# Four modulation tiles of each group on TensorE, and a reordered opening stage

**Profile.** One profiled execution on the slowest core, in us unless ns is written; L12 is line 12 of the kernel. 1 busy time (PEld: TensorE's weight loads), 2 busy tenths in 40 slices (PEclk: granted clock), 3 DMA queues, 4 the chain that ended last, 5 costly groups with the idle time before them and its releaser, 6 DMA issues. The chain is left out here.

```text
span 4048.0 us, 47898 instructions
## 1 busy us (share of the span) xinstructions
PE 3693.1 (91%) x19883; PEld 2952.1 (73%) x19883; DVE 2423.5 (60%) x3020; ACT 1267.9 (31%) x1349; POOL 230.1 (6%) x385
## 2 busy tenths in 40 slices
PE   7999778999999999999999699787997999899898
PEld 5756457799999999888888578376864776443576
DVE  6855767589776744555555553755545435794464
ACT  3322223334444444343343332212312101100233
POOL 0021010000000000000000000020000211000000
PEclk8899778999999999999999899888998999999899
DMA  9974166366677766666667452203643111554563
GB/s 360 394 241 124 49 247 241 115 210 226 247 255 255 246 237 225 245 238 241 248 233 255 162 192 85 89 6 125 220 170 122 32 43 54 150 152 129 180 240 135
DMA packets 253832, 750.76 MB, mean 185 GB/s; under 512 B 31632, under 2 KB 42980, under 8 KB 217904
## 3 DMA queue, kind: packets, MB, share of 16 engines
q1 hardware_dynamic: 225600, 651.74, 46.4%
q0 software_dynamic: 25552, 89.67, 6.3%
q10 hardware_dynamic: 2464, 6.29, 0.4%
HBM read 692.29 MB, written 54.75 MB: 185 GB/s over the span
## 5 line engine op out<-in xcount | busy, mean ns | idle before, releaser
L2335 DVE TENSOR_TENSOR expert_w_low<-expert_w,expert_w_high 128x2048 fp32r<-128x2048 f32 x256 | 586.7, 2292 | 555.0 <-ACT expert_w_high L2627 554.4
L2627 ACT ACTIVATE expert_w_high<-expert_w 128x2048 fp32r<-128x2048 f32 x256 | 489.5, 1912 | 434.0 <-PE bank L2616 410.5
L2557 PE MATMUL bank<-h_high,expert_w_high 128*128 128x256 f32 x2048 | 583.5, 285 | 8.4 <-DVE expert_w_low L2335 7.4
L2559 PE MATMUL bank<-h_high,expert_w_low 128*128 128x256 f32 x2048 | 580.3, 283 | 0.0
L2558 PE MATMUL bank<-h_low,expert_w_high 128*128 128x256 f32 x2048 | 580.2, 283 | 0.0
L289 DVE TENSOR_TENSOR weights_low<-weights,weights_high 128x1024 fp32r<-128x1024 f32 (+2 forms) x288 | 338.4, 1177 | 342.3 <-ACT weights_high L272 339.3
L272 ACT ACTIVATE weights_high<-weights 128x1024 fp32r<-128x1024 f32 (+2 forms) x288 | 293.8, 1022 | 494.2 <-PE bank L317 404.3
L2557 PEld LDWEIGHTS bank<-h_high,expert_w_high 128*128 128x128 f32 x2048 | 393.9, 192 | 9.3 <-DVE expert_w_low L2335 8.0
L2614 PE MATMUL bank<-expert_w_high,gated_acts_high 128*128 128x512 f32 x1024 | 398.3, 389 | 0.0
L2615 PE MATMUL bank<-expert_w_low,gated_acts_high 128*128 128x512 f32 x1024 | 398.3, 389 | 0.0
L2616 PE MATMUL bank<-expert_w_high,gated_acts_low 128*128 128x512 f32 x1024 | 398.3, 389 | 0.0
(11 more groups left out here) (680 smaller groups left out, 6126.0 us busy)
## 6 DMA issues: line engine op xcount, KB each, us to landing
expert_w<-in_peer_u_dram SPq DMA_DIRECT2D x128, 1024.0 KB, 6.0
expert_w<-in_peer_v_dram SPq DMA_DIRECT2D x128, 1024.0 KB, 4.9
weights<-in_w_in_dram SPq DMA_DIRECT2D x64, 1024.0 KB, 9.7
weights<-in_ada_w_dram SPq DMA_DIRECT2D x88, 512.0 KB, 9.1
weights<-in_w_in_dram SPq DMA_DIRECT2D x64, 512.0 KB, 8.7
weights<-in_w_out_dram SPq DMA_DIRECT2D x32, 1024.0 KB, 14.0
s_gates_w<-in_w_in_dram SPq DMA_DIRECT2D x64, 512.0 KB, 3.7
s_in_w<-in_w_in_dram SPq DMA_DIRECT2D x48, 512.0 KB, 4.1
```

The source lines that it names most:

```text
L2335: dve.tensor_tensor(wl[:, n % RING, :], w_sb[:, n % RING, :], wh[:, n % RING, :], ALU.subtract).then_inc(wl_ready, 1)
L2557: pe.matmul(o, uh[:, b, k, :], acts.h[:, k, :], start=(k == 0), stop=False)
L2559: mm = pe.matmul(o, ul[:, b, k, :], acts.h[:, k, :], start=False, stop=(k == KD - 1))
L2627: act.activation(wh[:, n % RING, :], w_sb[:, n % RING, :], ACT.Copy).then_inc(wh_ready, 1)
```

**Starting point.**

- time, median of 3 runs: 4049.91 us (4041.65 to 4052.2)
- the profiled execution's own time: 4049.91 us
- its span in the profile: 4048.0 us
- mean granted TensorE clock: 0.939
- TensorE busy (PE): 3693.1 us, 91%
- VectorE busy (DVE): 2423.5 us, 60%
- ScalarE busy (ACT): 1267.9 us, 31%
- GpSimd busy (POOL): 230.1 us, 6%

**Reference program.**

```python
def rms_norm(x, w):
    xf = x.astype(jnp.float32)
    y = xf * lax.rsqrt(jnp.mean(xf * xf, axis=-1, keepdims=True) + RMS_EPS)
    return (y * w.astype(jnp.float32)).astype(x.dtype)
...
def first_block(x, c, ada_w, ada_b, norm_mix, norm_ffn, w_in, cmp_pe, cmp_w1, cmp_w2, rel_bias,
...
    cond = jax.nn.silu(c)
    for l in range(DEPTH):
        mod = (cond @ ada_w[l] + ada_b[l])[:, None, :]
        sh1, sc1, g1, sh2, sc2, g2 = jnp.split(mod, 6, axis=-1)
        h = rms_norm(x, norm_mix[l]) * (1.0 + sc1) + sh1
        x = x + g1 * hybrid_mixer(h, w_in[l], cmp_pe[l], cmp_w1[l], cmp_w2[l], rel_bias, attn_out_norm[l],
                                  conv_w[l], conv_b[l], dt_bias[l], a_log[l], d_skip[l], ssm_norm[l], w_out[l])
        h = rms_norm(x, norm_ffn[l]) * (1.0 + sc2) + sh2
        x = x + g2 * peer_ffn(h, peer_wq[l], peer_subkeys[l], peer_u[l], peer_v[l])
    return rms_norm(x, norm_final)
```

**Patch.** Four tiles in each of the first five groups go to TensorE instead of two. The load of `x` is issued by SyncE instead of ScalarE, and ScalarE issues all eight first tiles at once. TensorE turns all three sets of vectors and makes the bucket limits before its first tiles; the first half of the bias products stands ahead of the turn of `x` and the second half behind it, ahead of the reduction of group 0. ScalarE evicts the biases in that order and makes its first four high parts between the two halves. VectorE makes the bucket masks earlier, and each group's gains ahead of the next group's additions instead of behind the first of them.

```diff
--- before.py
+++ after.py
@@ -850,7 +850,7 @@
 
     WIDTH, SLOTS = 1024, 8
     GROUPS = OPEN_GROUPS + MID_GROUPS
-    ON_PE = 2
+    ON_PE = 4
 
     def __init__(self, m, io, st, ctx):
         self.m, self.st, self.w = m, st, io["ada_w"][0]
@@ -1045,6 +1045,8 @@
                           .then_inc(rows_loaded[g], 16)
 
                 load_rows(0)
+                for t in range(TT):
+                    sp.dma_start(st.x[:, t, :], io["x"][0, t * P:(t + 1) * P, :]).then_inc(x_loaded, 16)
                 sp.wait_ge(rows_zero, 1)
                 load_rows(1)
                 load_rows(2)
@@ -1137,47 +1139,44 @@
                 index_masks()
                 vector_columns(0)
                 level_masks()
+                vector_columns(1)
+                vector_columns(2)
                 dve.wait_ge(cond_ready, 1)
 
                 for k in range(ada.ON_PE, KD):
                     ada.add(dve, k)
+                    if k == 5:
+                        bucket_limits()
+                        buckets()
                     if k == 8:
-                        vector_columns(1)
-                        vector_columns(2)
-                    if k == 9:
                         scale_rows()
-                        bucket_limits()
-                    if k == 11:
+                    if k == 10:
                         scaled_rows()
-                    if k == 12:
-                        buckets()
                     if k >= KD - 3:
                         w.make_low(dve, k - (KD - 3))
 
-                low_after = (9, 11, 12, 14, 15)
+                low_after = (9, 11, 13, 14, 15)
                 for g in range(1, OPEN_GROUPS):
                     u0 = (g - 1) * per_group + lead - 1
+                    w.make_low(dve, u0)
+                    gains(g - 1)
                     for k in range(ada.ON_PE, KD):
                         ada.add(dve, g * KD + k)
-                        if k == ada.ON_PE:
-                            w.make_low(dve, u0)
-                            gains(g - 1)
-                        if k in (5, 6):
-                            column_low(2 * (g - 1) + k - 5)
+                        if k in (6, 7):
+                            column_low(2 * (g - 1) + k - 6)
                         if k in low_after:
                             w.make_low(dve, u0 + 1 + low_after.index(k))
                 u = (OPEN_GROUPS - 1) * per_group + lead - 1
-                rest, mid = w.COUNT - u - 1, mid_tiles - ada.ON_PE
+                w.make_low(dve, u)
+                gains(OPEN_GROUPS - 1)
+                u += 1
+                rest, mid = w.COUNT - u, mid_tiles - ada.ON_PE
                 for i in range(mid):
                     ada.add(dve, open_tiles + ada.ON_PE + i)
-                    if i == 0:
-                        w.make_low(dve, u)
-                        gains(OPEN_GROUPS - 1)
-                        u += 1
-                    if i == 3:
+                    if i == 1:
                         column_low(6)
                         column_low(7)
-                    while i > 3 and (w.COUNT - u) * (mid - 4) > (mid - 1 - i) * rest:
+                    while i > 1 and (w.COUNT - u) * (mid - 2) > (mid - 1 - i) * rest:
                         w.make_low(dve, u)
                         u += 1
                 assert u == w.COUNT
@@ -1207,15 +1206,11 @@
                     c0, size = FIRST_COLUMNS[c]
                     act.activation(proj[:, tt, c0:c0 + size], m.banks[first_bank[c][tt]][:, 0:size], ACT.Copy).then_inc(evicted, 1)
 
-                for n in range(ada.SLOTS // 2):
+                for n in range(ada.SLOTS):
                     ada.load(act, n)
-                for t in range(TT):
-                    act.dma_start(st.x[:, t, :], io["x"][0, t * P:(t + 1) * P, :]).then_inc(x_loaded, 16)
                 act.wait_ge(cols_ready, 1)
                 act.activation(st.cond[:, :], st.vec.col("c", 0, KD), ACT.Silu)
                 act.activation(ada.factor[:, 0:KD, 7], st.vec.col("c", 0, KD), ACT.Silu).then_inc(cond_ready, 1)
-                for n in range(ada.SLOTS // 2, ada.SLOTS):
-                    ada.load(act, n)
                 act.wait_ge(x_loaded, 16 * TT)
                 for tt in range(TT):
                     A(act.activation(proj[:, tt, 0:D], st.x[:, tt, :], ACT.Square, accum_out=ms[:, tt:tt + 1]))
@@ -1227,22 +1222,21 @@
                     for i in range(8):
                         bank = bias_ring.get(act)
                         bias_ring.free(act.activation(bias[i // 4][:, i % 4, :], bank[:, :], ACT.Copy))
-                        if r == 0 and i % 2:
-                            w.make_high(act, i // 2)
                     act.drain().then_inc(bias_ready, 1)
 
                 act.wait_ge(mean_ready, 1)
                 act.activation(rms[:, :], ms[:, :], ACT.Sqrt).then_inc(root_ready, 1)
+                bias_rows(0)
                 for j in range(KD // 2):
                     bank = m.to_dve.get(act)
                     m.to_dve.free(act.activation(st.whole[:, 2 * j:2 * j + 2, :], view(bank[:, 0:1], [[T, 2], [1, T]]), ACT.Copy))
-                bias_rows(0)
+                for u in range(lead):
+                    w.make_high(act, u)
+                bias_rows(1)
 
                 u = lead
                 for g in range(OPEN_GROUPS):
                     columns(g)
-                    if g == 0:
-                        bias_rows(1)
                     while u < min((g + 1) * per_group + lead, open_units):
                         w.make_high(act, u)
                         u += 1
@@ -1299,30 +1293,25 @@
                         bias_ring.put(pe.matmul(bank[:, :], view(table[:, h:h + 1], [[0, P]]), onehot[:, :], start=True, stop=True))
 
                 pe.wait_ge(ident_ready, 1)
-                def vector_turn(g):
+                for g in range(3):
                     pe.wait_ge(rows_loaded[g], 16 * (len(Vectors.LISTS[g]) + (g == 2)))
                     bank = m.to_dve.take(pe)
                     m.to_dve.put(pe.transpose(bank[:, 0:P], rows[:, g, :], st.ident[:, :]))
-
-                vector_turn(0)
                 pe.wait_ge(cond_ready, 1)
-                ada.take(pe, 0)
-                vector_turn(1)
-                vector_turn(2)
                 pe.wait_ge(buckets_ready, 1)
                 bank = m.to_dve.take(pe)
                 for i in range(2):
                     mm = pe.matmul(bank[0:BUCKETS + 1, i:i + 1], limit_row[0:1, i, :], st.ones[0:1, :], start=True, stop=True)
                 m.to_dve.put(mm)
+                ada.take(pe, 0)
+                pe.wait_ge(onehot_ready, 1)
+                bias_products(0)
                 pe.wait_ge(scaled_ready, 1)
                 turn_to_columns(pe, m.to_dve, st.ident[:, :], lambda k, tt: proj[:, tt, k * P:(k + 1) * P], KD)
-                pe.wait_ge(onehot_ready, 1)
-                bias_products(0)
+                bias_products(1)
                 ada.reduce(pe, 0)
                 for g in range(1, OPEN_GROUPS):
                     ada.take(pe, g)
-                    if g == 1:
-                        bias_products(1)
                     for u in range((g - 1) * per_group, g * per_group):
                         multiply(u)
                     ada.reduce(pe, g)
```

**Effect.** The edit cost 0.76% of the run time.

The changed kernel takes 4078.2 us (median of 5 runs, 4068.74 to 4086.98) against 4047.04 us of the kernel before: ratio 1.0076, 95% interval 1.0054 to 1.0098. That is 31 us slower, where 6 us were forecast, and above the 4067 us at the top of the stated range.

A forecast was written before the change was run, and what follows sets the result against it. The prediction took TensorE to bound the opening stage, the only part affected: +12 us for added tiles in groups 2 to 4 and -6 us for moved bias products gave +6 us on 4049.9, or 4056 us, between 4042 and 4067.

The forecast's parts named there:

- second term: Between the reduction of group 0 and the first product with w_in: bias products removed, group 1's pair added, counted -6 us.
- That TensorE sets the end of the stage, and VectorE's relief buys nothing: Opening stage: TensorE ends it, so VectorE's loss of ten additions, about 13 us, gains nothing.
- About 4 us for each of groups 2 to 4, +12 us in all: Opening stage, groups 2 to 4: added pair at half clock, near 6.97 us, less the covered 2.75 us h_low wait.
- -6 us for the second half of the bias products: Ahead of the first product: four tiles, at most 14 us, replace 20.9 us; 7 us less, reduction a little later.
- The first loads are reordered, which I count as nothing: Start of the opening stage: the new order of the first loads was given no cost or gain.
- The strongest way to the other side: Opening stage: clock stays up, added pairs +1 us each, group 1 13.5 us earlier; 4039 us; chance of faster 0.12.
- That a difference above 0.3% is unlikely: Whole kernel: effects were put at 0.15 to 0.3%, so over 12 us either way was unlikely.

**Why the prediction was wrong.**

**The main cause.** The opening stage is bound by TensorE, and the two tiles per group that moved from VectorE to it are about 21 of the 30.5 us by which the stage ends later. With four tiles per group and the old order, the stage ended at 247.2 us against 225.8 us, and the kernel took 4068.25 us against 4052.05 us, a ratio of 1.0046 (1.0028 to 1.0064, which is 11 to 26 us). Of the 21.4 us, 1.0 came in group 0, 6.8 in group 1 and 13.5 behind the first product with w_in. The rest, 9 us, is the new order at the start. With x loaded by ScalarE again and the second half of the bias rows in a place of its own, the changed kernel's stage ended at 245.6 instead of 256.3 us, and the kernel took 4066.31 us against 4047.66 us of the kernel before.

The tiles made the kernel slower, but it was the order that the prediction had wrong. For the tiles it had counted 19 us (12 in groups 2 to 4, and 7 in group 1 inside its second term), close to the 21 us measured. For the new order it had counted a gain of 13 us (14 us of bias products gone from one stretch, 1 us for a later reduction), and the order cost 9 us.

Some words below: a take is TensorE's work on the modulation tiles of one group that it was given; the turn of x is its 32 transposes of the scaled rows; the reduction of a group is the 16 matmuls that sum the accumulator behind it.

**That TensorE sets the end of the stage, and VectorE's relief buys nothing: right.** VectorE has ten additions of 1.28 us fewer, and from 72 us to the end of the stage TensorE waits for VectorE 0.3 us in all; the stage still ends 30.5 us later.

**About 4 us for each of groups 2 to 4, +12 us in all: right for groups 3 and 4, 3 us too low for group 2.** The steps between the groups' first products grew from 25.9, 29.0 and 29.7 us to 32.9, 32.7 and 32.9 us, +14 us. The take of a group grew from 3.72, 6.00 and 5.50 us for two tiles to 12.76, 12.08 and 13.12 us for four, and the wait for h_low of 2.6 to 2.75 us behind it is gone, as forecast. The first of the three cost 7 us and not 4: the kernel before had run both tiles of that group at full clock (3.72 us). Changed kernel, busy time by stretch around that take (length, PE, PEld, DVE, ACT, POOL, PEclk, DMA share, GB/s):

```profile
109.00:112.00 3.00, 3.00 (x24) 3.00 (x23) 2.18 (x5) 1.34 (x4) 0.00 (x0) 0.79 1.05 386
112.00:115.00 3.00, 3.00 (x16) 3.00 (x16) 1.05 (x2) 2.00 (x4) 0.00 (x0) 0.50 1.05 388
...
121.00:124.00 3.00, 3.00 (x11) 2.68 (x11) 2.06 (x3) 0.00 (x0) 0.00 (x0) 0.50 0.67 214
124.00:127.00 3.00, 3.00 (x8) 2.31 (x7) 0.53 (x1) 0.00 (x0) 0.00 (x0) 0.50 0.97 342
```

The clock falls to 0.50 within the take and stays there for its whole rest and the first products behind it. TensorE is busy in every one of these microseconds, so this is not a wait. Four tiles would cost 7.44 us at full clock (twice 3.72); so by an estimate the 38 us of these three takes hold about 16 us of half clock.

**-6 us for the second half of the bias products, which leaves the stretch between the reduction of group 0 and the first product with w_in: wrong, and this is the step that failed.** It took the second half of the bias products (14.0 us) out of the stretch, put the added pair of group 1 in, and took the reduction at the head of the stretch to come "a little later". It was worked out from that stretch alone. The stretch did shrink, from 24.3 us (49.04 to 73.33) to 17.1 us (72.25 to 89.34), the 7 us of the forecast. But the reduction at its head came 23.2 us later, where about 1 us had been allowed. Net: +16.0 us instead of -6, 22 of the 25 us by which the sum missed. Of the 23.2 us, 14.0 are the turn of x, which starts at 46.94 instead of 32.98 us, and 9.2 come between its start and the reduction. What stood ahead of the reduction was never laid out for TensorE, and the added pair of group 0 had no term in the sum at all:

- In the kernel before TensorE idles 13.7 us ahead of the turn of x, until the rows of x are scaled and it starts at 32.98 us. Tiles that stand ahead of that point are nearly free: with four tiles in the old order, the wait fell from 13.7 to 8.7 us and the reduction came 1.0 us later. The change puts the tiles of group 0 behind all vector rows and eight bias products behind the tiles, ahead of the turn of x. From 19.24 us on TensorE then has only one gap left: 13.8 us of tiles, 14.0 of bias products, 6.5 of turning, 2.0 more of bias products, the gap of 6.35 us and 10.6 of bias products run end to end up to 72.25 us. VectorE had scaled the rows at 37.3 us; the turn of x began at 46.94. VectorE in the changed kernel:

```profile
34.81 2.48 DVE L1118 TENSOR_SCALAR projection_rows<-x_rows,norm_rinv 128x2048 f32<-128x2048 f32 x2
```

- "The first loads are reordered, which I count as nothing" was a miss of 7 us. The rows for the second transpose stood behind x in SyncE's queue and landed at 17.3 us. With x loaded by ScalarE again they were used at 10.3 us, and the stage ended at 249.2 instead of 256.3 us. What mattered was not the total traffic but what a small load that starts a chain stands behind.
- The gap of 6.35 us is ScalarE, which first makes four high parts of w_in (3.9 us) and then waits 3.15 us until the first half of the bias rows is stored, as both halves use one buffer. In the kernel before, ScalarE's wait ahead of the second half (5.07 us) was ended by TensorE and not by the store. With the second half in a place of its own the gap was 3.24 us and the stage ended 4.5 us earlier. ScalarE in the changed kernel:

```profile
54.03 3.89 ACT L971 ACTIVATE opening_w_high<-weights 128x1024 fp32r<-128x1024 f32 x4
61.07 1.09 ACT L1224 ACTIVATE projection_rows<-bank 128x512 f32<-128x512 f32 x2 [3.15 <-DMA bias_rows<-projection_rows]
```

- The same bias products are dearer in their new place. The first eight took 14.0 us; before they took 9.8 us (39.34 to 49.1), the first four of them 3.79.

**The strongest way to the other side, that the clock stays up and the added pairs cost 1 us each: did not come.** In the takes of groups 2 to 4 the clock fell to 0.50, and the four tiles of group 1 took 13.80 us at 0.50 from the first to the last. Where the added pair was moved behind two units of products, it did run in 3.63 us, but its tiles then held ring slots and stopped the loads (DMA share 0.19 and 0.32), and the kernel took 4099.88 us.

**That a difference above 0.3% is unlikely: wrong.** It was 0.76%. The bound rested on the size of the terms that had been counted, and the delay of 23.2 us ahead of the reduction was not among them.

**What stays open.** How much of the stage's time a clock kept up in those takes would give back was not measured; the one run that moved the pair also starved the ring. In the run with the new order and two tiles, the stage ended 10.4 us later than before. 4.7 of these lie behind the first product, mostly from waits for h_low of 5.26 and 5.42 us that neither the kernel before nor the changed one has, so they overstate the order; the 9 us are taken from the two kernels with four tiles. VectorE's own new order, with the gains ahead of the next group's additions, was not run apart; it is in the kernel whose stage ended at 245.6 us, 1.6 us ahead of the tiles alone. Each stage end is from one execution.

**What to carry to other kernels.**

Work taken out of a stretch between two marks has its full gain only if the mark at its head does not move: lay out the bottleneck engine's whole sequence from the last point where it idles, and see whether the work lands in idle time or fills it up. Moving work from an engine with spare time to the one that sets the end costs its full price, at the clock that stands there: ten additions, 12.8 us of VectorE, became 21 us at the end of the stage. Where small loads start a chain, keep large ones out of the queue ahead of them.

**What the runs showed of the hardware that was not expected.**

**A half-rate stretch that the clock records do not show.** In the first 47 us of the changed kernel the granted clock reads 1.00, but the small matmuls have the duration that they have elsewhere at 0.50. Instructions that use the tile, minimum, median and maximum ns: first the changed kernel from 18 to 34 us, then the kernel before from 84 to 160 us, where both clocks occur.

```profile
L914 PE MATMUL bank<-ada_factors,weights x64: 361/361/383, 19.2 to 32.7; 128*128 128x8 f32 x64
```

```profile
L914 PE MATMUL bank<-ada_factors,weights x96: 256/256/363, 92.9 to 154.7; 128*128 128x8 f32 x96
```

64 of them take 13.82 us there, the 13.80 us that they take from 75.68 us on with a granted clock of 0.50, and the bias products behind them run at a median of 1057 ns against 589 ns in the kernel before. The Trainium skill, TensorE: Matmul & The Clock Gate, section "Seeing it yourself", warns that the clock records of trn2 have been seen to be unreliable; the durations here bear that out. So the clock of a stretch is read from the duration of one instruction, and from the record only where the two agree.

**The clock stayed low, and fell, under matmuls without a gap.** Through 13.8 us of back-to-back matmuls of eight columns, from 19.24 to 33.06 us, every one ran at the half rate (361 ns at the least). In the take from 109.60 us on, the clock fell from full speed to 0.50 while TensorE was busy in every stretch, and it was still at 0.50 from 124 to 127 us, under the products with w_in.
